# Sample attention's buffers moved into space that prompt attention frees, loaded during it, and two top-k rounds moved ahead of the sample's first scores

### What is the reference?

```python
def sample_layer(...):
    a_all = concat([gather_pages(cache_a), new rows])      # k_cmp, v_cmp, k_slc, v_slc, 2 kv heads of 128
    w_all = concat([win_buf, new rows])                    # window of 512
    o_a = nsa_core(...)   # compressed + selected (top 16 blocks of 64) + window branch, each a softmax, gated
    c_all = concat([gather_pages(cache_c), new rows])      # k, v, one kv head
    o_c = dsa_core(...)   # top 256 keys by the indexer's score, then a softmax over them

def dsa_core(...):
    score = einsum('bth,bths->bts', wi, relu(einsum('bthd,bsd->bths', qi, kidx)))
    top_v, top_i = lax.top_k(score, 256)                   # 32 rounds of 8 in the kernel
    ...                                                    # q.k_g + bias, softmax, times v_g
```

### Which lines change?

Key slots `kn` keep their place, over the prompt's A queries. Around them, the turned keys `kT`, the value ring `vr`, the window's values `win_v`, the late value tiles `vx` and the bias of u = 2 get places over tensors that prompt attention is done with at different moments. SyncE waits for the last A score product of the prompt (`q_ps`) and loads the 8 key blocks of head 0 and the window's values of two sequences, then two more; GpSimd loads the first four value tiles after the projection phase and after the last A scores (`q_s`). The bias of u = 2 is loaded after body 0's keys. Value tile 22 is loaded first of SyncE's four C tiles and tile 23 first of GpSimd's, as soon as head 1 and the second unit's scores are done. Four top-k operations (two rounds) run at the start of the phase; the other 40 are spread over the 88 blocks.

```diff
@@ -61,6 +61,8 @@
 TOPB = 16
 NIX = 16
 EARLY_ROUNDS = 10
+FIRST_OPS = 4
+SPREAD = 2 * (32 - EARLY_ROUNDS) - FIRST_OPS
 NKR, NKT, NVR = 8, 8, 4
 XTW = 2 * PAST + 8
 EPS = 1e-6
@@ -325,14 +327,21 @@
         PTP = [att(f"PTP{i}", P, 1152) for i in range(2)]
         as_ = att("as_", P, 64)
 
-        smp, spos = region(base_free)
+        smp, _ = region(base_free)
         kn = [smp(f"kn{i}", P, 512) for i in range(NKR)]
-        s2 = spos[0]
-        keep, _ = region(apos[0] + 12 * 1024)
+        assert NKR * 512 == AH * T
+        cq_at = base_free + 4 * AH * T
+        ks_at = cq_at + 4 * CH * T
+        ck_at = ks_at + 8 * KVH * T
+        vn_at = ck_at + 4 * T
+        cv_at = vn_at + 8 * QT * CW
+        cmp_at = big0 - 8 * KVH * T
+        free_at = apos[0]
+        keep, _ = region(free_at + 12 * 1024)
         kc = keep("kc", P, DB * KVH * P)
         vc = keep("vc", P, DB * KVH * P)
         wrk = keep("wrk", P, LS)
-        sbias = [keep("sbias0", P, SX)]
+        sbias = [keep("sbias0", P, SX)] * 2
         ixn = [sb(f"ixn{i}", P, 4 * ID, at=base_free + 16 * ID * i) for i in range(NIX)]
         ixT = [sb(f"ixT{i}", ID, 512, at=base_free + 4 * AH * T + 4 * 512 * i) for i in range(4)]
         ixr = [sb(f"ixr{i}", P, 512, at=iq_at + 4 * 512 * i) for i in range(2)]
@@ -379,24 +388,32 @@
         xl = [second(f"xl{i}", P, 3 * 4 * P, F32R) for i in range(2)]
         xd = [sb(f"xd{i}", P, 3 * 4 * P, at=xl_at[i]) for i in range(2)]
         pesum = [sb(f"pesum{i}", P, CW, at=mask_at + 4 * CW * i) for i in range(4)]
-        at_, tpos = region(s2)
-        sbias = [sbias[0], sbias[0], at_("sbias1", P, SX)]
-        nbias = at_("nbias", P, 3 * TS)
-        kT_at = tpos[0]
-        kT = [at_(f"kT{i}", P, 512) for i in range(NKT)]
-        vr = [at_(f"vr{i}", P, NPG * P) for i in range(NVR)]
-        wv_at = tpos[0]
-        win_v = at_("win_v", P, 4 * 1024)
-        vx = [sb(f"vx{i}", P, NPG * P, at=(wv_at, kT_at)[i // 2] + i % 2 * 4 * NPG * P) for i in range(4)]
+        bias_at = tp[0]
+        vr = [sb(f"vr{i}", P, NPG * P, at=a) for i, a in enumerate((cmp_at, free_at, bias_at, bias_at + 4 * NPG * P))]
+        win_v = [sb(f"win_v{i}", P, 2 * 1024, at=a) for i, a in enumerate((ks_at, vn_at))]
+        vx = [sb(f"vx{i}", P, NPG * P, at=a) for i, a in enumerate((ks_at, vn_at, free_at + 12 * 1024, free_at + 12 * 1024 + 2 * 4 * DB * KVH * P + 4 * LS))]
+        sbias2 = [sb("sbias2a", P, 1024, at=big0), sb("sbias2b", P, SX - 1024, at=mask_at)]
+        at_, tpos = region(bias_at + 8 * 4 * T)
         sS = at_("sS", P, LS)
+        pT = at_("pT", P, 23 * P)
         sW = at_("sW", P, WIN + TS)
+        kT = [sb(f"kT{i}", P, 512, at=a) for i, a in enumerate((cq_at, cq_at + 2048, cq_at + 4096, cq_at + 6144, ck_at, cv_at))]
+        kT += [at_(f"kT{i}", P, 512) for i in (6, 7)]
+        assert tpos[0] <= free_at
+        at_, tpos = region(free_at + 4 * NPG * P)
         sC = at_("sC", P, P)
-        pT = at_("pT", P, 23 * P)
         imp = at_("imp", P, 5 * 40)
         bmask = at_("bmask", P, 2 * NSB)
         us = at_("us", P, 64)
         opart = at_("opart", P, 2 * P)
-        assert tpos[0] <= apos[0] + 12 * 1024
+        nbias = at_("nbias", P, 3 * TS)
+        assert tpos[0] <= free_at + 12 * 1024
+
+        def sample_bias(u, a, e):
+            if u < 2:
+                return sbias[0][:, a:e]
+            return sbias2[0][:, a:e] if e <= 1024 else sbias2[1][:, a - 1024:e - 1024]
+
         ou, _ = region(base_free)
 
         wo = [ou(f"wo{i}", P, KD * CW) for i in range(3)]
@@ -638,7 +655,9 @@
         kkneed = [kkneed[n | 1] for n in range(len(sblocks))]
         vneed, vc_ = [], [0] * NVR
         for m in range(24):
-            if m < 16 or m % 2:
+            if m == 23:
+                vneed.append((kb_in[3], 512 + 16 * NPG))
+            elif m < 16 or m % 2:
                 at = m % NVR if m < 20 else m % NVR - 1
                 vc_[at] += 16 * (8 if m < 16 else 16)
                 vneed.append((vr_in[at], vc_[at]))
@@ -739,8 +758,10 @@
                 eng.wait_ge(pv_b, m - NVR + 1)
             elif 20 <= m < 22:
                 eng.wait_ge(pv_s, 2)
-            elif m >= 22:
-                eng.wait_ge(kb_mm, 32 + len(sblocks))
+            elif m == 22:
+                eng.wait_ge(un_ps, 3)
+            elif m == 23:
+                eng.wait_ge(un_s, 2)
             slot, s = (vr[m % NVR] if m < 20 else vx[m - 20]), vneed[m][0]
             if m < 16:
                 for i in range(8):
@@ -901,7 +922,7 @@
 
             v.wait_ge(un_ps, 2 * u + 2 if u < 2 else 5)
             for f in range(4):
-                V.tensor_tensor(sS[:, 512 * f:512 * f + 512], bank[f][:, :], sbias[u][:, 512 * f:512 * f + 512], ALU.add)
+                V.tensor_tensor(sS[:, 512 * f:512 * f + 512], bank[f][:, :], sample_bias(u, 512 * f, 512 * f + 512), ALU.add)
             link(V.tensor_tensor(sS[:, PAST:LS], bank[4][:, 0:TS], nbias[:, u * TS:(u + 1) * TS], ALU.add))
             if u < 2:
                 s3 = sS[:, 0:PAST].rearrange("p (n s) -> p n s", s=64)
@@ -1064,7 +1085,6 @@
             sp.dma_start(wrk[:, :], d_sel).then_inc(kv_in, 16)
             for b in range(4):
                 sp.dma_start(sbias[0][32 * b:32 * b + 32, :], d_smp[0:2].rearrange("u r x -> (u r) x")).then_inc(sb_in, 16)
-            after(sp, 3)
             sw = I["state_a_win"][0]
 
             def keys(step, u):
@@ -1075,21 +1095,34 @@
                         sp.wait_ge(kb_tr, kb_gt[n - NKR] + 1)
                     key_block(sp, regs, n)
 
-            for step, u in STEPS:
+            def window_values(b):
+                sp.dma_start(win_v[b // 2 % 2][:, b % 2 * 1024:(b % 2 + 1) * 1024].rearrange("p (i c) -> p i c", c=256),
+                             sw[b, :, 1, :, :].rearrange("(i p) h c -> p i (h c)", p=P)).then_inc(wv_in, 16)
+
+            sp.wait_ge(q_ps, NUA)
+            keys("head", 0)
+            for b in range(2):
+                window_values(b)
+            sp.wait_ge(ph_pool, 1)
+            sp.wait_ge(q_o, NUA)
+            for b in range(2, 4):
+                window_values(b)
+            after(sp, 3)
+            for step, u in STEPS[1:]:
                 if step == "turn":
                     continue
                 keys(step, u)
-                if (step, u) == ("head", 0):
-                    for b in range(DB):
-                        sp.dma_start(sbias[2][16 * b:16 * b + 16, :], d_smp[2]).then_inc(mx_in, 16)
-                if (step, u) in (("body", 0), ("head", 2)):
-                    if u == 2:
-                        sp.wait_ge(pv_b, 8)
-                    for b in range(2 * u, 2 * u + 4):
-                        sp.dma_start(win_v[:, b % 4 * 1024:(b % 4 + 1) * 1024].rearrange("p (i c) -> p i c", c=256), sw[b, :, 1, :, :].rearrange("(i p) h c -> p i (h c)", p=P)).then_inc(wv_in, 16)
+                if (step, u) == ("body", 0):
+                    for h in range(2):
+                        for b in range(DB):
+                            sp.dma_start(sbias2[h][16 * b:16 * b + 16, :], d_smp[2][:, 0:1024] if h == 0 else d_smp[2][:, 1024:SX]).then_inc(mx_in, 16)
+                if (step, u) == ("head", 2):
+                    sp.wait_ge(pv_b, 8)
+                    for b in range(4, 8):
+                        window_values(b)
 
             page = pages_of(sp, regs)
-            for m in range(16, 24, 2):
+            for m in (22, 16, 18, 20):
                 values(sp, page, m)
 
             wout = I["w_out"][0].rearrange("(k p) n -> p k n", p=P)
@@ -1237,8 +1270,14 @@
             pool.wait_ge(d_out, 16 * outs)
             pool.drain().then_inc(ph_pool, 1)
 
+            after(pool, 2)
+            for m in range(2):
+                values(pool, page, m)
+            pool.wait_ge(q_s, NUA)
+            for m in range(2, 4):
+                values(pool, page, m)
             after(pool, 3)
-            for m in [*range(16), *range(17, 24, 2)]:
+            for m in (*range(4, 16), 23, 17, 19, 21):
                 values(pool, page, m)
             oy = O["y_prompt"].rearrange("a (i p) d -> p (a i) d", p=P)
             oys = O["y_sample"].rearrange("b t d -> (b t) d")
@@ -1810,7 +1849,7 @@
                         pe.wait_ge(wv_in, 64 * (u + 1))
                     c0 = (4 * u + b) * KVH * P
                     products = [(16, TS, vN[:, 0:CW], None, False), (21, TS, vN[:, CW:2 * CW], None, False), (22, NCS, vc[0:NCS, c0:c0 + CW], None, False)]
-                    products += [(17 + i, P, win_v[:, b * 1024 + i * 256:b * 1024 + (i + 1) * 256], None, False) for i in range(4)]
+                    products += [(17 + i, P, win_v[b // 2][:, b % 2 * 1024 + i * 256:b % 2 * 1024 + (i + 1) * 256], None, False) for i in range(4)]
                     for i in range(NPG):
                         m = 8 * u + 2 * b + i // 8
                         products.append((i, P, vr[m % NVR][:, i % 8 * 256:(i % 8 + 1) * 256], vneed[m] if i % 8 == 0 else None, i % 8 == 7))
```

(26 more changed lines are left out.)

### What does the profiler show before the change?

How to read it: one execution, slowest core, us unless ns; L and a number is a source line. 1 busy time by engine, 2 the same in 40 slices (tenths; PEclk the granted TensorE clock), 3 DMA queues, 4 the chain that set the end, 5 groups by cost and what they waited for, 6 DMA issues and landing times.

```text
span 1873.7 us, 35178 instructions
## 1 busy us (share of the span) xinstructions
PE 1709.0 (91%) x13549; PEld 1499.6 (80%) x13549; DVE 1078.9 (58%) x2125; ACT 663.6 (35%) x1349; POOL 221.8 (12%) x412
## 2 busy tenths in 40 slices
PE   5899989999899989999999999899975787779997
PEld 3788878889898878899999999877743444479997
DVE  4666576556444566444667783878755787343331
ACT  4555565556622322233113321144433333231110
POOL 1000000000001001342000000000021072800000
PEclk9999999999899999999999999969976798779998
DMA  9978787995423222466553333360028598843331
GB/s 235 272 215 228 208 209 214 275 279 177 128 75 100 73 64 86 129 196 205 176 170 79 79 103 90 103 211 1 1 82 232 175 314 248 244 149 124 110 115 45
DMA packets 280578, 291.41 MB, mean 156 GB/s; under 512 B 33365, under 2 KB 241734, under 8 KB 278477
## 3 DMA queue, kind: packets, MB, share of 16 engines
q1 hardware_dynamic: 238433, 210.82, 40.0%
q0 software_dynamic: 20000, 62.03, 10.0%
q10 hardware_dynamic: 21978, 16.30, 3.2%
HBM read 272.74 MB, written 29.14 MB: 161 GB/s over the span
## 4 chain that ended last, share of the span: by engine, by line
PE 76%; DMA 6%; DVE 6%; issue 5%; SPq 4%; ACT 2%; POOLq 0%; ACTq 0%; POOL 0%; DVEq 0%
PE bank L1613 6%; PE bank L1615 6%; PE bank L1614 6%; PE bank L1366 4%; PE bank L1365 4%; PE bank L1367 4%; PE bank L1913 4%; PE bank L1915 3%; PE bank L1914 3%; PE bank L1657 3%; PE bank L1658 3%; PE bank L1659 3%; PE bank L1343 3%; PE bank L1316 2%; DMA kn<-in_cache_a_kv_dram 2%
## 5 line engine op out<-in xcount | busy, mean ns | idle before, releaser
L1613 PE MATMUL bank<-h_lo,hw_hi 128*128 128x272 f32 x1024 | 305.9, 299 | 0.9 <-DVE hw_lo L2539 0.9
L1615 PE MATMUL bank<-h_hi,hw_hi 128*128 128x272 f32 x1024 | 296.1, 289 | 0.0
L1614 PE MATMUL bank<-h_hi,hw_lo 128*128 128x272 f32 x1024 | 294.7, 288 | 0.0
L1365 PE MATMUL bank<-w1hi,xl 128*128 128x256 f32 x768 | 225.9, 294 | 5.7 <-DVE hraw L2417 3.9
L1366 PE MATMUL bank<-w1lo,xh 128*128 128x256 f32 x768 | 218.1, 284 | 0.0
L1367 PE MATMUL bank<-w1hi,xh 128*128 128x256 f32 x768 | 218.0, 284 | 0.0
L1613 PEld LDWEIGHTS bank<-h_lo,hw_hi 128*128 128x128 f32 x1024 | 192.7, 188 | 13.0 <-issue 12.2
L1614 PEld LDWEIGHTS bank<-h_hi,hw_lo 128*128 128x128 f32 x1024 | 193.2, 189 | 1.5 <-issue 1.0
L1615 PEld LDWEIGHTS bank<-h_hi,hw_hi 128*128 128x128 f32 x1024 | 192.6, 188 | 0.0
L2369 DVE TENSOR_TENSOR xd<-bank,xd 128x256 f32<-128x256 f32 (+1 forms) x256 | 90.3, 415 | 141.1 <-ACT xd L1987 140.6
L2539 DVE TENSOR_TENSOR hw_lo<-hw_raw,hw_hi 128x1024 fp32r<-128x1024 f32 x64 | 78.2, 1222 | 141.7 <-ACT hw_hi L2126 119.1
(11 more groups left out here) (422 smaller groups left out, 3553.3 us busy)
## 6 DMA issues: line engine op xcount, KB each, us to landing
wa<-in_w_ada_dram SPq DMA_DIRECT2D x48, 1024.0 KB, 7.6
hw_raw<-in_w_in_dram SPq DMA_DIRECT2D x64, 512.0 KB, 4.0
xnat<-in_cache_a_kv_dram SPq DMA_DIRECT2D x248, 128.0 KB, 7.0
pw_raw<-in_w_in_dram SPq DMA_DIRECT2D x16, 1024.0 KB, 7.1
vr<-in_cache_a_kv_dram POOLq DMA_DIRECT2D x128, 128.0 KB, 5.8
wo<-in_w_out_dram SPq DMA_DIRECT2D x8, 2048.0 KB, 11.9
w1c<-in_a_cmp_w_dram SPq DMA_DIRECT2D x16, 512.0 KB, 6.7
kn<-in_cache_a_kv_dram ACTq DMA_DIRECT2D x64, 128.0 KB, 4.2
```

What stands on the lines that cost most here:

```text
L1365: mm(o, lo, wh, start=at, stop=False, skip_group_check=True)
L1613: mm(o, wh, hl[:, k, tc], start=(k == 0), stop=False)
L1614: mm(o, wl, hh[:, k, tc], start=False, stop=False)
L1615: last = mm(o, wh, hh[:, k, tc], start=False, stop=(k == KD - 1))
```

### What were the times without the change?

| what | value |
|---|---|
| time, median of 3 (lowest to highest) | 1874.83 us (1874.05 to 1880.69) |
| span of the profiled execution | 1873.7 us |
| busy: PE, DVE, ACT, POOL | 1709.0, 1078.9, 663.6, 221.8 us |
| DMA share, granted clock, 1280 to 1300 us (prompt attention) | 0.01, 1.00 |
| DMA share, granted clock, 1340 to 1360 us (prompt attention) | 0.00, 0.97 |
| DMA share, granted clock, 1400 to 1420 us (first keys of the sample) | 1.06, 0.50 |
| DMA share, granted clock, 1480 to 1500 us (head 1) | 0.25, 0.79 |
| DMA share, granted clock, 1540 to 1560 us (end of body 1) | 1.12, 0.74 |

### Did it help?

The edit saved 1.3% of the run time.

The changed kernel took 1853.4 us (median of 4 runs, 1847.8 to 1857.4) against 1877.8 us (4 runs) for the kernel before in the same comparison: ratio 0.9874, 95% interval 0.9843 to 0.9905. In a second comparison on another occasion the same code gave 0.9913, 0.9878 to 0.9948. The intervals overlap; their middles put the gain at about 16 and 24 us.

A forecast was written before the change was run, and what follows sets the result against it. VectorE, never idle from 1431.1 to 1469.4 us, was taken to bound body 0, with TensorE waiting. Gains of 23 to 24 us there and 1 to 3 at the end, less 1 to 2, gave about 25: 1850 us (1841 to 1861).

The forecast's parts named there:

- Head 0's products come near 14 us after the start: Start of sample attention: head 0 estimated at 14 us without a wait, products near 1405 instead of 1414.7 us.
- 12 top-k operations and the selection end near 1446 instead of 1469: Body 0 on VectorE: 12 operations (28.4 us) and 5 us of selection end near 1446, gaining 23 to 24 us.
- The body's first keys took 21 us beside four value tiles and a bias: Body 0's key loads (21.2 us before) would load alone, bringing the softmax step from 1431 to near 1412 us.
- 32 GpSimd issues and 6 MB beside prompt attention cost 1 to 2 us: Prompt attention: early loads run while VectorE is busy, 1 to 2 us lost.
- The queue of 96 GpSimd issues is only reordered; 1 to 3 us gained at the end: End of sample attention: issues from 1573 to 1639 us keep their number, so only 1 to 3 us gained.
- Body 1 moves as a whole: Body 1, after body 0: limited by the same DMA traffic in both kernels, so it shifts as a whole.
- The strongest way to the other side: Early loads disturb prompt attention's last 50 us and body 0's keys become the limit: near 1880 us; slower by over 0.5%: 0.02.

### Why the prediction held, and where a term of it was wrong

The forecast was 1850 us, 25 us faster; measured was 1853.4 us, a ratio of 0.9874 (and 0.9913 in a second comparison). The main cause is the early landing of the first 4 MB that SyncE loads, head 0's keys and the window's values. With these alone put back behind prompt attention the kernel took 0.9984 of the kernel before (0.9954 to 1.0014): nearly the whole gain is gone. In that run unit 0's probabilities were scaled 14.2 us later than in the changed kernel, 77.1 us after the start of sample attention instead of 62.9. With the value tiles put back as well the kernel took 1.0005. Unit 0's negated maximum, VectorE's last step on the first unit's scores, came 85.8 us after the start of sample attention before and 59.9 after. These 26.0 us are more than the 22.5 us between the two profiled spans. They are 12.0 us from head 0's scores, 9.25 us from a wait at the body's softmax step that is gone, and 4.7 us from two top-k operations. The wait went because the bias of u = 2 no longer loads ahead of the body's keys; no run put the bias back alone, so its worth in time beside early keys is not measured.

**"Head 0's products come near 14 us after the start".** Right, and a little better: 11.9 us against 23.9 before. With the keys late it was 19.5 us with the value tiles early and 22.6 us with them late too.

**"12 top-k operations and the selection end near 1446 instead of 1469".** Right: VectorE reached the last step of body 0 at 52.6 us instead of 78.5, and was busy without a gap all the way. The two top-k operations that body 0 loses were worth what they last: with all four put back into the spread, the maximum came 4.9 us later, for two operations of 2.37 us each. The time rose by 5 us too (0.9941 against 0.9913), within overlapping intervals.

**"The body's first keys took 21 us beside four value tiles and a bias", and would load alone.** The size was right and the culprit only half named. With the value tiles loaded late, beside the keys, those keys still landed in 5 to 6 us, and the maximum moved by 1.9 us. With all loads late again, but the bias of u = 2 still issued after body 0's keys, they landed in 9.7 us and the step that waits for them came 10.5 us earlier than in the kernel before. In the trace of the kernel before, the DMA engines moved 356 GB/s ahead of the bias's packets, 179 among them and 345 behind them, at full share each time. So it was the eight bias loads, into 16 partitions each, that held the keys up, and moving 4 MB of values into prompt attention gave some 2 to 3 us at the end of body 0. The times, 0.9935 without and 0.9874 and 0.9913 with early values, leave it open whether a few us more come from them elsewhere. What the prediction left out is the step behind: the exponential stands in ScalarE's program behind the copies of head 1's first keys. With head 0's keys and the window's values late, those copies made it 6.6 us later, nearly as much as the 7.6 us by which head 0's keys delayed the maximum.

**"32 GpSimd issues and 6 MB beside prompt attention cost 1 to 2 us".** The early loads are 8 MB by their sizes (2 of keys, 2 of window values, 4 of value tiles), not 6. They cost nothing that shows: from the last A score product against the selected keys to the start of sample attention it took 52.1 us before, 50.9 and 50.3 us in two profiles of the changed kernel, and 50.4 us with no early loads at all.

**"The queue of 96 GpSimd issues is only reordered; 1 to 3 us gained at the end".** This term failed, by its sign. The queue did stay (64.9 us against 65.9), but the stretch from its last issue to the output projection grew from 16.5 to 20.8 us. Tile 21 is now loaded last, and TensorE takes the tiles in order, so the products of 21, 22 and 23 all follow the last landing, 3 us each. With tile 23 last again the stretch was 15.7 us; some 3 of these 5 us went into a longer queue, and the time was not to be told from the changed kernel (0.9892). The prediction had counted the issues, and not the work that waits behind the last of them.

**"Body 1 moves as a whole".** Nearly: 2.3 us were lost between unit 0's maximum and the last GpSimd issue, within the 4 us by which two profiles of the same code differ there. The stretch of the output projection took 2.0 us more, 218.0 to 219.9 us. Its products took 204.7 us in both; the 2.0 us lie behind the issue of the last output, and their cause is open.

That the forecast of 25 us met the measured 24.4 us so closely is in part luck. The same code gave 16 us in the second comparison, the lost 4.3 us at the end and the lost 2.3 us ahead of it were not in the sum, and 5.1 us of the 22.5 us between the two profiles come from stretches in which single executions differ by as much.

**The strongest way to the other side, disturbed prompt attention and keys as the limit of body 0 (1880 us).** Neither happened. In the changed kernel VectorE waited for nothing from head 0's scores to the maximum. With the value tiles late it waited 0.85 us for TensorE at the end of body 0, and with all loads late 2.0 us: this is as near as the keys came to be the limit.

### What carries over to other kernels?

Look for stretches in which the DMA engines are idle just ahead of a stretch that waits for its first loads, and find space that comes free in the first: here 4 MB moved so were worth about 1% of the time. Count the loads that stand in a queue ahead of what is waited for, by how long they keep the engines and not by their bytes: 1 MB of bias in rows of 8 KB held up keys more than 4 MB of values did. When loads are reordered at the end of a phase, ask what work is left behind the last one, and let the consumer's order and the loader's end on the same tile; here it took the tail from 20.8 to 15.7 us, though not the time by more than its noise. When loads are moved, look also at what an engine does in program order behind the data that now comes later: here an exponential stood behind key copies.

### What did the runs show of the hardware?

While eight loads of 128 KB, each into 16 partitions, were in flight, the DMA engines moved 179 GB/s at full share (1404 to 1415 us), against 356 just before (1397 to 1402) and 345 just after (1416 to 1425); with the same other loads and without these it was about 350 GB/s too. Packets of other loads took about twice their time meanwhile: 337 instead of 181 ns for 4096 bytes. The Trainium skill, "DMA: Bandwidth & Descriptors", section "Rules for kernel authors", gives 128 partitions and at least 1 MiB per transfer as the way to full bandwidth; on the partitions the trace agrees in direction, and adds that such a load slows the transfers beside it; the value pages beside it, of 128 KB each into 128 partitions, moved at about 350 GB/s in all without being as large as the rule asks. No run here loaded the bias into more partitions, so whether the 16 partitions or something else about these rows is the reason stays open. Halving the rows and issuing them later, at 1424 to 1432 us with fewer loads beside them, brought them in after 3.2 and 4.3 us instead of 12.2. It is not a cure: with the window's values queued behind the same half rows, the engines moved 188 GB/s at full share while these were in flight and 348 after them.

Key loads on SyncE's and ScalarE's queues slowed together beside the bias, to 21.0 and 16.1 us, and GpSimd's value pages to 13.8. The Trainium skill, "DMA: Bandwidth & Descriptors", section "Issuing engines are not separate DMA queues", says that transfers started by different engines run on the same 16 DMA engines and interleave; these three numbers agree.

TensorE's granted clock was 0.50 while it waited for keys at 1400 to 1420 us before, and 1.00 in the same stretch after. From the softmax step on this was worth nothing in body 0, since VectorE set its end; what the lower clock cost ahead of that step was not separated from the wait for keys.
